# One root for two norms, and an earlier eviction: reordered norm factors in the two attentions of a fused kernel

## The chip, the core and the metric

The kernel runs on one core of a Trainium2 chip. The metric is the device time of one execution in microseconds (us). The engines are TensorE (PE, with its weight loads shown as PEld), VectorE (DVE), ScalarE (ACT), GpSimd (POOL) and SyncE (SP), which issues every DMA here. Each engine works through its own instructions in the order in which they were written, and waits on semaphores that the other engines raise.

## The reference

Two models run one behind the other on 256 tokens of width 1024, all in float32. The first model (two layers) ends with a norm, `_rms_norm(x, g_final)`. The second model begins with a norm of that result and has two layers: layer 0 mixes with plain causal attention (`moba_mixer`; with 256 tokens there is one block), layer 1 with latent attention (`mla_mixer`).

```
def rms_norm(x, g):
    y = xf * lax.rsqrt(jnp.mean(xf * xf, axis=-1, keepdims=True) + RMS_EPS)
    return (y * g).astype(x.dtype)
...
x = first_block(...)                      # ends with _rms_norm(x, g_final)
h = x
for i in range(DEPTH):                    # 0: moba_mixer, 1: mla_mixer
    hn = rms_norm(h, norm_mix[i])
    h = h + mix(hn)
    f = conv_ffn(rms_norm(h, norm_ffn[i]), ...)
    h = h + f
return rms_norm(h, norm_final)

def mla_mixer(xn, w_in, q_norm, w_uq, kv_norm, w_ukv, w_o, cos_r, sin_r):
    c = xn @ w_in                                         # 384 + 256 + 32 columns
    cq, ckv = rms_norm(c[..., :384], q_norm), rms_norm(c[..., 384:640], kv_norm)
    kr = c[..., 640:]                                     # one rotated key for all heads
    qf = (cq @ w_uq).reshape(B, S, 16, 96)
    kv = (ckv @ w_ukv).reshape(B, S, 16, 128)
    ...                                                   # rotate, causal softmax, weigh, @ w_o
```

## The kernel before

Activations lie feature by feature: 128 features on the partitions, 256 tokens along the free dimension, `X[:, k, 0:SEQ]` for k = 0 to 7. To keep float32 accuracy, each operand is split in a high part (`whi` of a weight, `OPH` of an activation) and a low rest (`wlo`, `OPL`), and every product is three matmuls (lines L421 to L423). A weight chunk of 1 MB is loaded by SP into one of three `raw` buffers, ACT makes its high part (L400, two halves), DVE its low part (L415, two halves). A job is a PSUM bank that PE fills and one engine evicts; each eviction is followed, on ACT and on DVE, by the split of the chunk three further on (`split_next`), and SP loads the next chunk when a low part is done.

The norms are not applied ahead of a product. Products are made of the raw activations times the gain, and the factor of a token (one over the root of its mean square) is multiplied in at eviction. `factor(0)` to `factor(3)` are four rows of 256 tokens in `KDUP`; `inverse_root` makes one on ACT as exp(-0.5 ln(x)) (L904 and L908). Square sums over all partitions come from a matmul with ones (L897, L852).

Both attentions are hand-written lists, `plan`: each engine walks through the same list and does its own part of each entry. In the first attention `F`, `A` and `V_` are PE's fill of a job, ACT's eviction and split, and DVE's split, of the jobs q0, k0, v0, q1, k1, q2, ... (two blocks of 128 features each); `mix0` holds the norm work. `Ra(i)`/`Rb(i)` rotate block pair i (0 to 3 are q0 to q3, 4 to 7 are k0 to k3): SP copies the pair with swapped rows by four DMAs (L2545), DVE multiplies the swapped copy by the sine (L2556), POOL the pair itself by the cosine (L2567), DVE adds (L2560). `s_(p)` are the scores of head pair p on PE (L1390), mask and maximum on DVE (L1432, L1435), exponentials on ACT (L1459); `n_(p)` inverts the sums on DVE (L1440) and multiplies on POOL (L1485); `t_(p)` turns the weights on PE (L1408), `w_(p)` weighs the values (L1417). The scores of all pairs use one pair of banks, so that scores p+1 wait for the exponentials of p.

In the second attention `L(0)` to `L(2)` are the three latent products, evicted by ACT (L2778); `M(...)` are norm entries; `K(i)`, `J(i)` and `V_(i)` are jobs of keys, queries and values, keys and queries evicted by DVE with their factor (L2821, L2802); `Ra`/`Rb` rotate with a matmul (L2491) and a table product on DVE (L2502), the cosine on POOL and the sum on DVE (L2507); `sc`, `mx`, `ex`, `n_` are as above, with the mask made on PE (L1401). `Z(name)` is DVE's share of a job's split, written apart. K and J jobs alternate between two banks: K(0), J(0), K(1), J(1), ... and L(2) stands in the bank of K(0).

The entries of the norms in the first attention are, in the old list: `(mix0, 0)` both square sums on PE, the two roots on ACT and the factor's products on DVE; `(mix0, 1)` the factor turned into columns (PE, L948); `(mix0, 2)` eight blocks of `X` times the final norm's factor on DVE (L3206).

Of the kernel before, what the change touches and what calls it, by code (L numbers as in the profile page):

```python
# [20 lines left out]
ALU = mybir.AluOpType  # L21
# [14 lines left out]
EPS = 1e-6  # L36
# [213 lines left out]
def program(nc, known, stream, first, con, gate_b, b_s, w_s, last_gain, out):  # L250

    with ExitStack() as ctx:
# [70 lines left out]
        def factor(i):  # L323
            return flat(KDUP[:])[:, SEQ * i:SEQ * (i + 1)]
# [2061 lines left out]
        class Jobs:  # L2386
# [773 lines left out]
        sum1 = PairedSquares("first_final")  # L3160
# [19 lines left out]

        def mix0_act(e):
            inverse_root(e, "first_final", factor(0), sum1.tot.mem[:, 0:SEQ], 1.0 / D, sum1.full, sum1.tot.read["act"])
            inverse_root(e, "norm_mix0", factor(1), factor(1), 1.0 / D, sum2.tot.read["dve"], ("mix0_log",))

        def mix0_dve(e):
            r = factor(1)
            for point in due(e, ("factor_made", "first_final"), sum2.full):
                e.wait_ge(*point)
            nc.vector.tensor_tensor(r, factor(0), factor(0), ALU.mult).then_inc(*raises(("mix0_squared",)))
            e.wait_ge(*when(("mix0_squared",)))  # L3190
            nc.vector.tensor_tensor(r, sum2.tot.mem[:, 0:SEQ], r, ALU.mult).then_inc(
                *raises(sum2.tot.read["dve"]))
            for point in due(e, ("factor_made", "norm_mix0")):
                e.wait_ge(*point)
            nc.vector.tensor_tensor(r, r, factor(0), ALU.mult).then_inc(*raises(("mix0_factor",)))
            e.wait_ge(*when(("mix0_factor",)))
            nc.vector.tensor_tensor(factor(2), con_("cos2"), factor(1), ALU.mult).then_inc(*raises(("moba_cos",)))
            nc.vector.tensor_tensor(factor(3), con_("sin2"), factor(1), ALU.mult).then_inc(*raises(("moba_sin",)))


        def x_normed(e):
            for k in range(KD):
                for point in due(e, op0.block(k), sum1.sq[k // 2].full, sum2.sq[k // 2].full, ("factor_made", "first_final")):
                    e.wait_ge(*point)
                x = x_block(k)
                nc.vector.scalar_tensor_tensor(x, x, vec("g_final", k), factor(0), ALU.mult,  # L3206
                                               ALU.mult).then_inc(*raises(("x_normed", k)))

        mix0 = Extra({0: lambda e: (sum1.add(e), sum2.add(e)),
                      1: lambda e: turn_factor("moba", fbank, factor(1), e, ("mix0_factor",))},  # L3210
                     {0: mix0_act}, {0: mix0_dve, 1: lambda e: take_columns("moba", fbank, 0, e), 2: x_normed})
# [16 lines left out]
        plan = [[(qkv_jobs, ("together", (qkv.at["q0"], qkv.at["k0"])))], A("q0"), V_("q0"), A("k0"), V_("k0"),  # L3228
                [(mix0, 0)], F("v0"), [(mix0, 1)], A("v0"), Ra(0), Ra(4), Rb(0), Rb(4), V_("v0"), [(mix0, 2)],
                F("q1"), A("q1"), s_(0), V_("q1"), n_(0),  # L3230
                F("k1"), A("k1"), s_(1), V_("k1"), n_(1),
                F("q2"), A("q2"), Ra(1), Ra(5), t_(0), Rb(1), Rb(5), V_("q2"),
                F("k2"), w_(0), A("k2"), s_(2), t_(1), V_("k2"), n_(2),
                F("q3"), w_(1), A("q3"), s_(3), Ra(2), Ra(6), Rb(2), Rb(6), V_("q3"), t_(2), n_(3),
# [56 lines left out]
        def latent_act(total, out):  # L3291
# [4 lines left out]
        KVF, KVC, QF, KEY, X1, A0, A1, A2, SX, KVS = range(10)  # L3296
# [5 lines left out]
                     {X1: mix1_dve, KVF: latent_dve(sumkv, factor(2)),  # L3302
# [7 lines left out]
        for j in mk + mv:  # L3310
# [219 lines left out]
```

## Time and profile before

| what | value |
|---|---|
| median of 3 runs | 1112.26 us (1111.94 to 1114.04) |
| the profiled execution's own time | 1110.76 us |
| its span, first to last instruction | 1108.9 us |
| mean granted TensorE clock | 0.999 of full speed |
| PE busy | 1074.7 us (97%) |
| DVE busy | 718.7 us (65%) |
| ACT busy | 592.5 us (53%) |
| POOL busy | 141.1 us (13%) |

The profiled execution lies 1.5 us under the median of the three runs, and 1.86 us of its time lie outside the span. The first attention's list runs from about 507 to 605 us of the span, the second's from about 817 to 905 us; between and behind them stand the two feed-forward stages.

### The profile page before, as it was taken

The numbers are of one execution on the slowest core, as the hardware profiler recorded it, in microseconds if no ns is written. First come the engines' busy times: TensorE is split into PE (matmuls) and PEld (weight loads), VectorE is DVE, ScalarE is ACT, GpSimd is POOL, SyncE is SP. The second block draws the span as 40 slices with busy tenths as digits, with TensorE's granted clock in tenths as the row PEclk, the third lists the DMA queues.
The fourth block names the chain that finished last, engine by engine and source line by source line (L and its number), as shares of the span: only waits on it lengthen the run. The fifth ranks groups of instructions, "written<-read, shape, count | busy, mean of one in ns | idle before, by whom it ended". The sixth has DMA issues, their size and how long they took to land.

```text
span 1108.9 us, 19862 instructions
## 1 busy us (share of the span) xinstructions
PE 1074.7 (97%) x8078; PEld 952.5 (86%) x8078; DVE 718.7 (65%) x1219; ACT 592.5 (53%) x981; POOL 141.1 (13%) x165
## 2 busy tenths in 40 slices
PE   9999999999999999899999999999989999999998
PEld 7877878656878898599889999999987799999997
DVE  4665566387463867876774686676676666676674
ACT  4552675555154657665564654444574555554454
POOL 0000010342020000613421100000015310000000
PEclk9999999999999999999999999999999999999999
DMA  9732121377413332054644355545543243645551
GB/s 385 295 121 79 68 76 39 131 270 246 154 39 114 138 137 79 1 190 150 213 134 137 129 197 191 208 166 190 187 158 112 81 148 116 228 157 185 205 191 43
DMA packets 25242, 168.77 MB, mean 152 GB/s; under 512 B 3264, under 2 KB 3264, under 8 KB 5312
## 3 DMA queue, kind: packets, MB, share of 16 engines
q1 hardware_dynamic: 25152, 167.51, 42.9%
q8 instruction: 64, 1.05, 0.4%
q14 instruction: 26, 0.21, 0.1%
HBM read 164.35 MB, written 1.05 MB: 149 GB/s over the span
## 4 chain that ended last, share of the span: by engine, by line
PE 86%; DVE 6%; ACT 4%; issue 2%; POOL 1%; DMA 1%; SPq 0%; DVEq 0%; ACTq 0%; POOLq 0%
PE bank L421 24%; PE bank L423 23%; PE bank L422 23%; DVE wlo L415 2%; ACT whi L400 2%; PE bank L1524 2%; PE bank L467 2%; PE bank L1390 2%; PE bank L1534 1%; PE bank L1544 1%; PE bank L1417 1%; PE bank L430 1%; PE bank L1408 1%; PE bank L1263 1%; DVE STAT L1567 1%
## 5 line engine op out<-in xcount | busy, mean ns | idle before, releaser
L421 PE MATMUL bank<-OPH,whi 128*128 128x256 f32 (+1 forms) x1700 | 516.8, 304 | 4.9 <-ACT AV L2778 2.7
L423 PE MATMUL bank<-OPH,wlo 128*128 128x256 f32 (+1 forms) x1700 | 508.4, 299 | 0.0
L422 PE MATMUL bank<-OPL,whi 128*128 128x256 f32 (+1 forms) x1700 | 508.4, 299 | 0.0
L415 DVE TENSOR_TENSOR wlo<-raw,whi 128x1024 fp32r<-128x1024 f32 (+1 forms) x256 | 305.7, 1236 | 107.8 <-ACT whi L400 107.4
L421 PEld LDWEIGHTS bank<-OPH,whi 128*128 128x128 f32 x1700 | 324.8, 191 | 23.3 <-issue 5.9
L422 PEld LDWEIGHTS bank<-OPL,whi 128*128 128x128 f32 x1700 | 325.0, 191 | 10.7 <-issue 1.2
L423 PEld LDWEIGHTS bank<-OPH,wlo 128*128 128x128 f32 x1700 | 324.9, 191 | 10.4
L400 ACT ACTIVATE whi<-raw 128x1024 fp32r<-128x1024 f32 (+1 forms) x256 | 255.9, 1050 | 88.3 <-PE bank L423 88.3
L421 PE MATMUL bank<-whi,OPH 128*128 128x256 f32 (+2 forms) x272 | 93.5, 344 | 2.6 <-DVE OPL L785 1.4
L422 PE MATMUL bank<-wlo,OPH 128*128 128x256 f32 (+2 forms) x272 | 91.1, 335 | 0.0
L423 PE MATMUL bank<-whi,OPL 128*128 128x256 f32 (+2 forms) x272 | 91.0, 335 | 0.0
L2686 ACT ACTIVATE TILE<-PROJ,FIRST 128x256 f32<-128x256 f32 x44 | 24.1, 594 | 84.1 <-DVE PROJ L2717 84.1
L1598 POOL TENSOR_TENSOR TILE<-TILE,STAT 128x512 f32<-128x512 f32 (+1 forms) x48 | 43.8, 935 | 121.1 <-DVE STAT L1589 121.1
L421 PEld LDWEIGHTS bank<-whi,OPH 128*128 128x128 f32 x272 | 51.5, 189 | 8.9 <-issue 2.8
L1124 ACT ACTIVATE PROJ<-bank 128x512 f32<-128x512 f32 x33 | 19.7, 597 | 72.3 <-PE bank L423 72.3
L2723 DVE SCALAR_TENSOR_TENSOR TILE<-PROJ,FIRST,TILE 128x256 f32<-128x256 f32 x88 | 38.8, 483 | 26.4 <-ACT TILE L2686 25.6
L422 PEld LDWEIGHTS bank<-wlo,OPH 128*128 128x128 f32 x272 | 51.5, 190 | 4.1 <-issue 0.2
L423 PEld LDWEIGHTS bank<-whi,OPL 128*128 128x128 f32 x272 | 51.5, 189 | 3.8
L888 POOL TENSOR_TENSOR TILE<-TILE 128x512 f32<-128x512 f32 x15 | 21.8, 1454 | 256.0 <-ACT TILE L880 255.2
L2697 ACT ACTIVATE OPH<-TILE 128x512 fp32r<-128x512 f32 x22 | 13.9, 632 | 62.2 <-DVE TILE L2738 62.2
L1577 ACT ACTIVATE TILE<-bank,STAT 128x512 f32<-128x512 f32 (+1 forms) x48 | 29.2, 612 | 33.0 <-DVE STAT L1567 33.0
L1485 POOL TENSOR_TENSOR TILE<-TILE,STAT 128x128 f32<-128x128 f32 x64 | 36.6, 602 | 74.5 <-DVE STAT L1440 74.5
(281 smaller groups left out, 1150.5 us busy)
## 6 DMA issues: line engine op xcount, KB each, us to landing
raw<-in_stream SPq DMA_DIRECT2D x143, 1024.0 KB, 4.8
PROJ<-in_stream SPq DMA_DIRECT2D x5, 1024.0 KB, 18.2
raw<-in_stream SPq DMA_DIRECT2D x4, 1056.0 KB, 9.4
PROJ<-PROJ SPq DMA_DIRECT2D x32, 64.0 KB, 4.2
FIRST<-in_first SPq DMA_DIRECT2D x1, 1248.0 KB, 6.1
C<-in_con SPq DMA_DIRECT2D x1, 1157.5 KB, 7.3
FIRST<-in_first SPq DMA_DIRECT2D x1, 1024.0 KB, 8.1
out<-PROJ SPq DMA_DIRECT2D x4, 256.0 KB, 2.1
```

The costliest lines, as they stand in the source:

```text
L400: nc.scalar.activation(c.w[0][:, part], c.raw[:, part], ACT.Copy).then_inc(*raises(c.hi[h]))
L415: nc.vector.tensor_tensor(c.w[1][:, part], c.raw[:, part], c.w[0][:, part].bitcast(F32), ALU.subtract).then_inc(*raises(c.lo[h]))
L421: nc.tensor.matmul(out, w[0], x[0], start=start, stop=False, skip_group_check=skip)
L422: nc.tensor.matmul(out, w[0], x[1], start=False, stop=False, skip_group_check=skip)
L423: return nc.tensor.matmul(out, w[1], x[0], start=False, stop=stop, skip_group_check=skip)
L467: mm = nc.tensor.matmul(row.mem[32 * j:32 * j + 32, 256 * n:256 * (n + 1)], COND[:, 2 * k:2 * k + 32], c.raw[:, k * 256:(k + 1) * 256], st ...
L1390: mm = nc.tensor.matmul(self.S[p][r].mem[:, at:at + n], q[:, b * P:(b + 1) * P], k[:, 0:n], start=i == 0 and b == 0, stop=i == len(pairs_) ...
L1485: nc.gpsimd.tensor_tensor(x, x, STAT[:, p, 1, i:i + 1].broadcast_to([P, n]), ALU.mult).then_inc(*raises(("p_normed", self.name, p, r) if b ...
L1577: nc.scalar.activation(self.E[j][r].mem[:, 0:n], self.S[j][r].mem[:, 0:n], ACT.Exp, bias=STAT[:, j % 8, 0, r:r + 1], accum_out=STAT[:, j % ...
L1598: nc.gpsimd.tensor_tensor(x, x, STAT[:, j % 8, 1, r:r + 1].broadcast_to([P, n]), ALU.mult).then_inc(*raises(("p_normed", self.name, j, r)))
L2686: nc.scalar.activation(t1[c].mem[:, b * SEQ:(b + 1) * SEQ], pad[c % 2][:, b, 2:SEQ + 2], ACT.Identity, bias=vec("conv_b", 22 * l + j + b), ...
L2723: ins = nc.vector.scalar_tensor_tensor(x, pad[c % 2][:, b, tap:tap + SEQ], vec("conv_w", 66 * l + 22 * tap + j + b), x, ALU.mult, ALU.add)
```

## The change

In the first attention the second norm's factor is made straight from the two square sums. Before, it was made in steps: root of the first sum, its square times the second sum (DVE), a second root, times the first. Now DVE makes `sum1*EPS/D + EPS*EPS` and adds `sum2/D`, and ACT takes one root; that is the whole product of both factors. The final norm's own factor, which only the update of `X` needs, is taken later (entry `XR`), and the update of `X` is split into four entries of two blocks (`XN`).

In the second attention the third latent is evicted ahead of the key factor's root, its split is a separate entry behind that root, the operand of its two blocks and their squares (`A2`) come in between, the query sum (`QF`) and the shared key move ahead of the factor's columns (`KVC`), which now stand behind the fill of K(1), and `Z("K3")` moves from behind J(2) to behind the maximum of pair 1.

```
 class Jobs.step:
                 if what == "low" and who == "dve":
                     self.product.split_next(e, who, self.product.jobs[i])
+                if what == "evict":
+                    self.product.empty_bank(e, who, self.product.jobs[i], ahead=False)
+                if what == "split":
+                    self.product.split_next(e, who, self.product.jobs[i])
...
-        sum1 = PairedSquares("first_final")
+        sum1 = PairedSquares("first_final", ("act", "dve"))
...
+        def final_factor(e):
+            inverse_root(e, "first_final", factor(0), sum1.tot.mem[:, 0:SEQ], 1.0 / D, sum1.full, sum1.tot.read["act"])
+
+        def mix0_sum(e):
+            for point in due(e, sum1.full, sum2.full):
+                e.wait_ge(*point)
+            nc.vector.tensor_scalar(factor(1), sum1.tot.mem[:, 0:SEQ], EPS / D, EPS * EPS, ALU.mult,
+                                    ALU.add).then_inc(*raises(sum1.tot.read["dve"]))
+            for point in due(e, sum1.tot.read["dve"]):
+                e.wait_ge(*point)
+            nc.vector.scalar_tensor_tensor(factor(1), sum2.tot.mem[:, 0:SEQ], 1.0 / D, factor(1), ALU.mult,
+                                           ALU.add).then_inc(*raises(sum2.tot.read["dve"]))
+
         def mix0_act(e):
-            inverse_root(e, "first_final", factor(0), sum1.tot.mem[:, 0:SEQ], 1.0 / D, sum1.full, sum1.tot.read["act"])
-            inverse_root(e, "norm_mix0", factor(1), factor(1), 1.0 / D, sum2.tot.read["dve"], ("mix0_log",))
-
-        def mix0_dve(e):
-            r = factor(1)
-            for point in due(e, ("factor_made", "first_final"), sum2.full):
-                e.wait_ge(*point)
-            nc.vector.tensor_tensor(r, factor(0), factor(0), ALU.mult).then_inc(*raises(("mix0_squared",)))
-            e.wait_ge(*when(("mix0_squared",)))
-            nc.vector.tensor_tensor(r, sum2.tot.mem[:, 0:SEQ], r, ALU.mult).then_inc(
-                *raises(sum2.tot.read["dve"]))
+            inverse_root(e, "norm_mix0", factor(1), factor(1), None, sum2.tot.read["dve"], ("mix0_log",))
+
+        def mix0_tables(e):
             for point in due(e, ("factor_made", "norm_mix0")):
                 e.wait_ge(*point)
-            nc.vector.tensor_tensor(r, r, factor(0), ALU.mult).then_inc(*raises(("mix0_factor",)))
-            e.wait_ge(*when(("mix0_factor",)))
             nc.vector.tensor_tensor(factor(2), con_("cos2"), factor(1), ALU.mult).then_inc(*raises(("moba_cos",)))
             nc.vector.tensor_tensor(factor(3), con_("sin2"), factor(1), ALU.mult).then_inc(*raises(("moba_sin",)))
...
-        def x_normed(e):
-            for k in range(KD):
+        def x_normed(e, i):
+            for k in (2 * i, 2 * i + 1):
...
-        plan = [[(qkv_jobs, ("together", (qkv.at["q0"], qkv.at["k0"])))], A("q0"), V_("q0"), A("k0"), V_("k0"),
-                [(mix0, 0)], F("v0"), [(mix0, 1)], A("v0"), Ra(0), Ra(4), Rb(0), Rb(4), V_("v0"), [(mix0, 2)],
+        M = lambda i: [(mix0, i)]
+        plan = [[(qkv_jobs, ("together", (qkv.at["q0"], qkv.at["k0"])))], A("q0"), V_("q0"), M(SUM), A("k0"), V_("k0"), M(ROOT), F("v0"), M(COL), A("v0"), Ra(0), Ra(4), Rb(0), Rb(4), V_("v0"), M(XR),
                 F("q1"), A("q1"), s_(0), V_("q1"), n_(0),
-                F("k1"), A("k1"), s_(1), V_("k1"), n_(1),
-                F("q2"), A("q2"), Ra(1), Ra(5), t_(0), Rb(1), Rb(5), V_("q2"),
-                F("k2"), w_(0), A("k2"), s_(2), t_(1), V_("k2"), n_(2),
-                F("q3"), w_(1), A("q3"), s_(3), Ra(2), Ra(6), Rb(2), Rb(6), V_("q3"), t_(2), n_(3),
+                F("k1"), A("k1"), s_(1), V_("k1"), n_(1), M(XN[0]),
+                F("q2"), A("q2"), Ra(1), Ra(5), t_(0), Rb(1), Rb(5), V_("q2"), M(XN[1]),
+                F("k2"), w_(0), A("k2"), s_(2), t_(1), V_("k2"), n_(2), M(XN[2]),
+                F("q3"), w_(1), A("q3"), s_(3), Ra(2), Ra(6), Rb(2), Rb(6), V_("q3"), t_(2), n_(3), M(XN[3]),
                 F("k3"), A("k3"), s_(4), t_(3), V_("k3"), n_(4),
...
-                     {X1: mix1_dve, KVF: latent_dve(sumkv, factor(2)),
+                     {X1: mix1_dve, KVD: latent_dve(sumkv, factor(2)),
...
+        L2_out, L2_split = ([(Jobs(la), (what, 2))] for what in ("evict", "split"))
-        plan = [..., M(X1), L(2)[:1], M(KVS), M(KVF), L(2)[1:], M(A2), K(0), M(KVC), M(QF), M(KEY), J(0), Ra(0), K(1),
+        plan = [..., M(X1), L(2)[:1], M(KVS), L2_out, M(KVD), M(A2), M(KVF), L2_split, K(0), M(QF), M(KEY), J(0), K(1)[:1], M(KVC), Ra(0), K(1)[1:],
                 Rb(0), J(1),
-                sc(0), mx(0), ex(0), K(2), Ra(1), K(3), Rb(1), n_(0), J(2), Z("K3"),
-                sc(1), mx(1), ex(1), J(3), n_(1), Z("Q2"),
+                sc(0), mx(0), ex(0), K(2), Ra(1), K(3), Rb(1), n_(0), J(2),
+                sc(1), mx(1), Z("K3"), ex(1), J(3), n_(1), Z("Q2"),
```

(The two lines of the second list are cut at their start, where nothing changes.) Behind the change the same code stands 4 to 10 lines lower, so L2556 becomes L2560, L2560 becomes L2564, L3206 becomes L3212, L3287 becomes L3296, L2821 becomes L2825 and L2802 becomes L2806.

What DVE does in the first attention from the split of q1's chunk to the first mask and maximum stood in this order (`KDUP` holds the factors, `FIRST` holds `X`, `C` the rotation tables, `PROJ` the queries and keys):

```order
L415 TENSOR_TENSOR wlo<-raw,whi 128x1024 x6
L3189 TENSOR_TENSOR KDUP<-KDUP 128x256
L3191 TENSOR_TENSOR KDUP<-bank,KDUP 128x256
L3195 TENSOR_TENSOR KDUP<-KDUP 128x256
L3197 TENSOR_TENSOR KDUP<-C,KDUP 128x256
L3198 TENSOR_TENSOR KDUP<-C,KDUP 128x256
L955 COPY VA<-bank 128x2
L2556 TENSOR_TENSOR PROJ<-PROJ,KDUP 128x512 x2
L2560 TENSOR_TENSOR PROJ<-PROJ 128x512 x2
L415 TENSOR_TENSOR wlo<-raw,whi 128x1024 x2
L3206 SCALAR_TENSOR_TENSOR FIRST<-FIRST,KDUP 128x256 x8
L1432 TENSOR_TENSOR bank<-bank,C 128x4x128
```

And with the change:

```order
L415 TENSOR_TENSOR wlo<-raw,whi 128x1024 x4
L3191 TENSOR_SCALAR KDUP<-bank 128x256
L3195 SCALAR_TENSOR_TENSOR KDUP<-bank,KDUP 128x256
L415 TENSOR_TENSOR wlo<-raw,whi 128x1024 x2
L3204 TENSOR_TENSOR KDUP<-C,KDUP 128x256
L3205 TENSOR_TENSOR KDUP<-C,KDUP 128x256
L955 COPY VA<-bank 128x2
L2560 TENSOR_TENSOR PROJ<-PROJ,KDUP 128x512 x2
L2564 TENSOR_TENSOR PROJ<-PROJ 128x512 x2
L415 TENSOR_TENSOR wlo<-raw,whi 128x1024 x2
L1432 TENSOR_TENSOR bank<-bank,C 128x4x128
```

The factor's three products became two instructions that stand before the last split, and the eight updates of `X` are gone from ahead of the mask; two of them each now stand behind the reciprocals of pairs 1, 2 and 3 and behind the split at q2.

On ACT in the second attention, from the root of the layer's own norm (the first two rows) to the root of the query factor (the last two), the order was:

```order
L908 ACTIVATE KDUP<-KDUP 128x256
L904 ACTIVATE KDUP<-KDUP 128x256
L908 ACTIVATE KDUP<-KDUP 128x256
L2778 ACTIVATE AV<-bank0 128x256 x2
L400 ACTIVATE whi1<-raw2 128x1024 x2
L843 ACTIVATE TILE2<-AV 128x256 x2
L921 ACTIVATE OPH<-AV,FIRST 128x256 x2
L904 ACTIVATE KDUP<-KDUP 128x256
L908 ACTIVATE KDUP<-KDUP 128x256
```

And with the change:

```order
L908 ACTIVATE KDUP<-KDUP 128x256
L2782 ACTIVATE AV<-bank0 128x256 x2
L843 ACTIVATE TILE2<-AV 128x256 x2
L921 ACTIVATE OPH<-AV,FIRST 128x256 x2
L904 ACTIVATE KDUP<-KDUP 128x256
L908 ACTIVATE KDUP<-KDUP 128x256
L400 ACTIVATE whi1<-raw2 128x1024 x2
L904 ACTIVATE KDUP<-KDUP 128x256
L908 ACTIVATE KDUP<-KDUP 128x256
```

The third latent's eviction (L2778, now L2782), its squares and its operand moved ahead of the key factor's root, and the split moved behind it.

On DVE in the second attention, from the key factor's sum (first row) to the maximum of pair 2, two pieces changed. Before:

```order
L3287 SCALAR_TENSOR_TENSOR KDUP<-bank6,KDUP 128x256
L415 TENSOR_TENSOR wlo1<-raw2,whi1 128x1024 x2
L932 SCALAR_TENSOR_TENSOR OPL<-AV,FIRST,OPH 128x256 x2
L2821 TENSOR_TENSOR PROJ<-bank0,KDUP 128x512
L955 COPY VA<-bank4 128x2
...
L2802 SCALAR_TENSOR_TENSOR PROJ<-bank0,KDUP 128x256
L415 TENSOR_TENSOR wlo2<-raw0,whi2 128x1024 x2
L1435 TENSOR_REDUCE STAT<-bank2 128x2 x2
L2802 SCALAR_TENSOR_TENSOR PROJ<-bank0,KDUP 128x512
```

And with the change:

```order
L3296 SCALAR_TENSOR_TENSOR KDUP<-bank6,KDUP 128x256
L932 SCALAR_TENSOR_TENSOR OPL<-AV,FIRST,OPH 128x256 x2
L415 TENSOR_TENSOR wlo1<-raw2,whi1 128x1024 x2
L2825 TENSOR_TENSOR PROJ<-bank0,KDUP 128x512
...
L2806 SCALAR_TENSOR_TENSOR PROJ<-bank0,KDUP 128x256
L1435 TENSOR_REDUCE STAT<-bank2 128x2 x2
L415 TENSOR_TENSOR wlo2<-raw0,whi2 128x1024 x2
L2806 SCALAR_TENSOR_TENSOR PROJ<-bank0,KDUP 128x512
```

The low rest of the third latent's operand (L932) now stands ahead of the split, K(0)'s eviction (L2821) still behind both, and the maximum of pair 1 (L1435) ahead of the split of K(3) instead of behind it.

## Rows read from the trace of the kernel before

**Rows 1.** The profile's page: busy time and its share of the span, by engine.

```profile
PE 1074.7 (97%) x8078; PEld 952.5 (86%) x8078; DVE 718.7 (65%) x1219; ACT 592.5 (53%) x981; POOL 141.1 (13%) x165
```

**Rows 2.** PE's waits, 505 to 565 us: total, times, longest us.

```profile
PE bank L1390 <- ACT TILE L1459: 2.1, 1, 2.1
...
PE bank L1408 <- POOL TILE L1485: 0.7, 2, 0.4
```

**Rows 3.** The same view, 815 to 900 us.

```profile
PE bank L421 <- ACT AV L2778: 2.7, 1, 2.7
...
PE bank L852 <- ACT TILE L843: 0.4, 1, 0.4
```

**Rows 4.** Busy time by window behind the second attention; length, PE, PEld, DVE, ACT, POOL, clock, DMA.

```profile
898.00:1104.00 206.00, 205.60 (x1478) 194.65 (x1476) 138.45 (x176) 104.45 (x138) 5.16 (x4) 1.00 0.46 161
```

**Rows 5.** Timeline: splits, columns of the first factor, a factor's sum and root (start, duration, idle before).

```profile
508.09 4.74 DVE L415 TENSOR_TENSOR wlo<-raw,whi 128x1024 fp32r<-128x1024 f32 x4 [1.93 <-ACT whi L400]
...
515.12 0.33 PE L948 MATMUL bank<-FIRST,KDUP 128*128 128x128 f32 x1 [1.43 <-DVE KDUP L3195]
...
825.28 0.42 DVE L3287 SCALAR_TENSOR_TENSOR KDUP<-bank,KDUP 128x256 f32<-128x256 f32 x1
825.74 0.42 ACT L904 ACTIVATE KDUP<-KDUP 128x256 f32<-128x256 f32 x1 [1.03 <-DVE KDUP L3287]
```

**Rows 6.** Timeline: k0's swapped copy, its sine product, the first scores.

```profile
510.90 2.61 SPq L2545 DMA_DIRECT2D PROJ<-PROJ  x4
...
518.69 0.69 DVE L2556 TENSOR_TENSOR PROJ<-PROJ,KDUP 128x512 f32<-128x512 f32 x1 [2.00 <-DMA PROJ<-PROJ]
...
521.79 0.38 PE L1390 MATMUL bank<-PROJ 64*128 64x128 f32 x2 [0.48 <-DVE PROJ L2560]
```

**Rows 7.** Timeline: the eight updates of X.

```profile
523.88 3.24 DVE L3206 SCALAR_TENSOR_TENSOR FIRST<-FIRST,KDUP 128x256 f32<-128x256 f32 x8
```

**Rows 8.** Timeline of POOL: a cosine product beside DVE, two alone, pair 3's norm.

```profile
538.21 1.76 POOL L2567 TENSOR_TENSOR PROJ<-PROJ,KDUP 128x512 f32<-128x512 f32 x1
...
551.87 2.51 POOL L2567 TENSOR_TENSOR PROJ<-PROJ,KDUP 128x512 f32<-128x512 f32 x2
...
560.63 1.90 POOL L1485 TENSOR_TENSOR TILE<-TILE,STAT 128x128 f32<-128x128 f32 x4 [6.25 <-DVE STAT L1440]
```

**Rows 9.** Timeline: the second attention from the third latent's eviction to the first scores.

```profile
826.51 0.64 ACT L2778 ACTIVATE AV<-bank 128x256 f32<-128x256 f32 x2
...
828.93 0.71 ACT L843 ACTIVATE TILE<-AV 128x256 f32<-128x256 f32 x2
829.54 0.90 ACT L921 ACTIVATE OPH<-AV,FIRST 128x256 fp32r<-128x256 f32 x2
...
828.22 2.36 DVE L415 TENSOR_TENSOR wlo<-raw,whi 128x1024 fp32r<-128x1024 f32 x2 [2.52 <-ACT whi L400]
...
831.29 0.68 DVE L2821 TENSOR_TENSOR PROJ<-bank,KDUP 128x512 f32<-128x512 f32 x1
...
834.38 0.48 PE L2491 MATMUL bank<-PROJ,C 128*128 128x256 f32 x1 [0.79 <-DVE PROJ L2802]
...
838.60 0.38 PE L1390 MATMUL bank<-PROJ 64*128 64x128 f32 x2
```

**Rows 10.** Timeline: scores of pairs 1 and 3, and what DVE does between.

```profile
845.56 2.81 DVE L415 TENSOR_TENSOR wlo<-raw,whi 128x1024 fp32r<-128x1024 f32 x2
846.82 0.39 PE L1401 MATMUL bank<-MASKS 128*128 128x256 f32 x1
...
851.25 0.38 PE L1390 MATMUL bank<-PROJ 64*128 64x128 f32 x2 [1.77 <-ACT TILE L1459]
851.24 2.55 DVE L415 TENSOR_TENSOR wlo<-raw,whi 128x1024 fp32r<-128x1024 f32 x2
853.71 1.01 DVE L1435 TENSOR_REDUCE STAT<-bank 128x2 f32<-128x256 f32 x2
...
857.25 0.38 PE L1390 MATMUL bank<-PROJ 64*128 64x128 f32 x2
```

More of the change, by code:

```diff
@@ L3207, in x_normed @@
                                                ALU.mult).then_inc(*raises(("x_normed", k)))
-        mix0 = Extra({0: lambda e: (sum1.add(e), sum2.add(e)),
-                      1: lambda e: turn_factor("moba", fbank, factor(1), e, ("mix0_factor",))},
-                     {0: mix0_act}, {0: mix0_dve, 1: lambda e: take_columns("moba", fbank, 0, e), 2: x_normed})
+        SUM, ROOT, COL, XN, XR = 0, 1, 2, range(3, 7), 7
+        mix0 = Extra({SUM: lambda e: (sum1.add(e), sum2.add(e)),
+                      COL: lambda e: turn_factor("moba", fbank, factor(1), e, ("factor_made", "norm_mix0"))},
+                     {ROOT: mix0_act, XR: final_factor},
+                     {SUM: mix0_sum, ROOT: mix0_tables, COL: lambda e: take_columns("moba", fbank, 0, e),
+                      **{XN[i]: lambda e, i=i: x_normed(e, i) for i in range(4)}})
         rt = swap_by_dma("moba", 8, lambda i: qkv.qk[:, 2 * i:2 * i + 2, :], factor(2), factor(3),
@@ L3295, in program @@
                 latent_operand((sumq, opq, (0, 1)))]
-        KVF, KVC, QF, KEY, X1, A0, A1, A2, SX, KVS = range(10)
+        KVF, KVC, QF, KEY, X1, A0, A1, A2, SX, KVS, KVD = range(11)
         mix1 = Extra({KVC: lambda e: turn_factor("mla", fbank2, factor(2), e, ("factor_made", "kv_norm")),
@@ L3340, in program @@
         W = lambda i, ks: [(beside, (i, ks))]
-        plan = [[(Jobs(la), ("together", (0, 1)))], M(SX), L(0)[1:], M(A0), L(1)[1:], M(A1), M(X1), L(2)[:1], M(KVS), M(KVF), L(2)[1:], M(A2), K(0), M(KVC), M(QF), M(KEY), J(0), Ra(0), K(1),
+        L2_out, L2_split = ([(Jobs(la), (what, 2))] for what in ("evict", "split"))
+        plan = [[(Jobs(la), ("together", (0, 1)))], M(SX), L(0)[1:], M(A0), L(1)[1:], M(A1), M(X1), L(2)[:1], M(KVS), L2_out, M(KVD), M(A2), M(KVF), L2_split, K(0), M(QF), M(KEY), J(0), K(1)[:1], M(KVC), Ra(0), K(1)[1:],
                 Rb(0), J(1),
-                sc(0), mx(0), ex(0), K(2), Ra(1), K(3), Rb(1), n_(0), J(2), Z("K3"),
-                sc(1), mx(1), ex(1), J(3), n_(1), Z("Q2"),
+                sc(0), mx(0), ex(0), K(2), Ra(1), K(3), Rb(1), n_(0), J(2),
+                sc(1), mx(1), Z("K3"), ex(1), J(3), n_(1), Z("Q2"),
                 sc(2), mx(2), ex(2), tu(0), tk(0), Ra(2), V_(0), n_(2), Rb(2), V_(1),
```

## The prediction

> **What bounds the kernel now.** I first read the busy times on the page: PE works in 97% of the span, the next engine, DVE, in 65% [rows 1]. So a change that takes no matmul away can win only where PE waits, about 34 us in all. I then asked PE's waits for the two stretches that the diff touches. In the first attention PE waits 2.1 us for the exponentials of pair 0 and 0.7 us for POOL's normed weights of pair 3 [rows 2]. In the second it waits 2.7 us for the eviction of the third latent and 0.4 us for the query's squares [rows 3]. Four more waits, read one by one in the timeline, come below at their places. Last I asked whether time won there reaches the end: behind the second attention PE is busy in 205.60 of 206.00 us [rows 4], so a shift passes through whole. For each wait the reader should ask what comes next to hold PE once it is gone.
>
> **First attention, the factor.** PE has filled v0 and wants the columns at 515.12 - 1.43 = 513.7, and waits 1.43 us [rows 5]. Of DVE's four low halves from 508.09 to 512.83 [rows 5] the first chunk takes half, 2.37 us, to 510.46. There the two new sums stand, 0.42 us each with a short gap [rows 5], so they end at 511.4; one root on ACT, two instructions of 0.42 us [rows 5], ends at 512.3. The second chunk follows on DVE to 513.8. The columns no longer wait: 1.4 us won at this place.
>
> But PE's next work, q1, takes the same time, and the first scores then come 1.4 us sooner to a wait that they had already. They need the rotated k0, and this needs the swapped copy, which SP issues from 510.90 on, behind q1's low part, the one that still ends at 510.46. DVE took it up at 518.69, after 2.00 us in which it waited for the DMA alone, and the scores began at 521.79, 3.1 us later, 0.48 us after PE was free for them [rows 6]. In these 3.1 us stand the same sine product, POOL's cosine product and two additions as before. Nothing on this chain is made earlier, so the scores start at 521.8 again and the wait grows from 0.5 to 1.9 us. Net: 0. Bounds: 0, or up to 1.4 us if the copy lands earlier. I take 0, since the row names the DMA.
>
> **First attention, the updates of X.** Eight updates, 3.24 us, stood between the split and pair 0's mask [rows 7]; with the maximum and the exponentials behind them PE waited 2.1 us [rows 2]. Without them the exponentials end 3.2 us earlier, so the wait is gone with 1.1 us to spare: +2.1. The updates come back as four entries of 0.81 us. DVE is busy in 65% of the span [rows 1], and most of these entries fall where it waited for a DMA or for PE; without this cover they would cost 3.24 us together. The last one stands behind pair 3's reciprocal, exactly while POOL makes the four products (1.90 us from 560.63, [rows 8]) on which PE already waits 0.7 us [rows 2]. An update reads two operands from SBUF, like the rotation's products, and a POOL product beside those took 1.76 us, where two alone took 2.51, or 1.26 each [rows 8]. So 0.5 us were lost beside some 0.7 us of DVE work (the sine product of [rows 6]). Two updates can cost between 0 and their whole 0.81 us; I take half, -0.4.
>
> The Trainium skill's page "SBUF — State Buffer" (section "Who interferes with whom") says that a DVE instruction with two SBUF inputs and a GpSimd instruction that reads SBUF exclude each other, each for its whole length. By that rule the loss would be the full 0.8 us and the sum 3.7 us instead of 4.1; the row above agrees in kind, but shows less than a whole instruction lost.
>
> **Second attention, up to the first scores.** ACT stood idle 1.03 us until 825.74 for the key factor's sum, then made the root [rows 5], then the eviction (0.64 us from 826.51), and PE started K(0) at 827.2, when that was done [rows 9]. Now the eviction starts when ACT is free, at 825.74 - 1.03 = 824.7, and ends at 825.35: K(0) starts 1.8 us sooner. The squares (0.71 us) and the operand (0.90 us, both [rows 9]) follow at once, to 826.95, which removes the 0.4 us wait [rows 3]; the root ends at 827.8 and only then the split begins, 0.65 us later than before (827.15). So DVE's low parts move from 828.22 to 828.9 and end at 831.2 (2.36 us), and K(0)'s eviction, 0.68 us behind them, ends at 831.9 as before [rows 9].
>
> That is the new wait. K(1) takes K(0)'s bank. PE took from 827.2 to 834.38 - 0.79 = 833.6 for K(0), the columns, the query sum, the key and J(0) [rows 9], 6.4 us with 0.4 us of waiting; without the columns (about 0.3 us, [rows 5]) and the wait this is 5.7, so PE is at K(1) at 831.1 and waits 0.8 us. K(1) and the columns take 1.55 and 0.3 us (the rotation, K(1) and J(1) took 4.2 us from 834.38 to 838.60 for 32 instructions, 0.13 us each) and end at 833.75. Behind K(0)'s eviction on DVE come the query sum, the key's product, and after ACT's root J(0)'s eviction: 831.9 + 0.42 + 0.84 + 0.7 = 833.9. The rotation waits 0.15 instead of 0.79 us [rows 9] and the first scores start at 833.9 + 2.7 = 836.6 instead of 838.60: +2.0. Bounds: +3.9 if none of the three waits came back, +1.0 if the split is a further 1 us late, since everything behind it on DVE, and PE's K(1), rotation and J(1), move with it one to one.
>
> **Second attention, pairs 1 and 2.** The mask of pair 1 begins at 846.82 (two matmuls, to 847.3), but DVE was in the split until 845.56 + 2.81 = 848.4 [rows 10]. The maximum now starts 0.95 us sooner, and so do the exponentials; the scores of pair 2 wait 0.9 instead of 1.77 us [rows 10]. The split then runs 848.4 to 850.7, J(3)'s eviction (0.69 us) to 851.4, the next split, 2.55 us [rows 10], to 853.9: the maximum of pair 2, formerly at 853.71, starts 0.2 us later although PE is 0.9 us ahead. From the end of a maximum (848.4 + 1.0) to the next scores at 851.25 it took 1.9 us; so a maximum that ends at 854.9 gives them at 856.8, and the scores of pair 3 start 0.4 us sooner than at 857.25 [rows 10]. Of 0.9 us 0.4 stays. Bounds: 0 and 0.9.
>
> **Sum.** 0 + 2.1 - 0.4 + 2.0 + 0.4 = 4.1 us. Against the profiled execution's own 1110.76 us that is 1106.7. The median of the runs shown is 1.5 us above that execution, and a new median is forecast from it: 1112.26 - 4.1 = **1108.2 us**.
>
> **Rivals.** (1) *The key's copy lands earlier and the factor's 1.4 us stay.* For it: the copy stands in the queue behind a weight load, and a copy can be delayed by what moves beside it. Against it: both are issued when they were. 1112.26 - 5.5 = 1106.8. (2) *DVE gives back more in the second attention.* The two splits that moved on DVE make K(1) and pair 3 wait longer: +1.0 and 0 instead of 2.0 and 0.4, which leaves 2.7: 1109.6. For it: the new order puts 2.36 us ahead of K(0)'s eviction with no idle time left. Against it: both were worked out from rows. (3) *The updates come back.* Each of the four entries delays the next mask by its 0.81 us, or POOL by as much, and PE waits for it: 4.1 + 0.4 - 3.24 = 1.3 us left, 1111.0, not to be told from no change. For it: three of the four stand beside POOL's norm. Against it: only pair 3's weights were waited for. (4) *Slower: the split ahead of K(0)'s eviction waits for its chunk.* The price is one to one from the point where K(0)'s eviction ends after 831.9; it decides where it ends over 4.1 us later, at 836.0, and 6.5 us late gives 1112.26 + 2.4 = 1114.7. For it: nothing behind the split on DVE can pass it. Against it: the old split's wait was put down to ACT, not to a load [rows 9], and it now comes 0.65 us later.
>
> **Numbers.** The forecast has a chance of 0.53, rival 1 0.14, rival 2 0.20, rival 3 0.10, rival 4 0.03. Faster by over 0.2% (2.2 us, about what can be told from no change) are the forecast and rivals 1 and 2: 0.87; the same 0.10; slower 0.03. The range reaches past rival 1 with the bounds of its own terms and past rival 2 with the 0.8 us of the updates: 1106.0 to 1110.2. The three runs lie 2.1 us apart, which it takes in.
>
> **What will show it.** Right: in the changed profile no wait ahead of the columns, one of about 1.9 us ahead of the first scores with DVE held by the DMA, none ahead of pair 1's scores, about 1.1 us on POOL at pair 3; in the second attention 0.8 us ahead of K(0), 0.8 us at K(1) for DVE's L2825, and two waits of 0.9 and 0.5 us at the scores of pairs 2 and 3. Wrong: a key copy that lands before 518, a wait at K(1) over 2 us, or new waits on POOL at pairs 1 and 2.

## The result: 7.3 us faster, more than the waits account for

The changed kernel takes 1105.37 us (median of 4 runs, 1104.47 to 1108.01), the kernel before 1112.64 us beside it (1111.94 to 1114.04). The ratio is 0.9939, with a 95% interval of 0.9921 to 0.9956: faster by 4.9 to 8.8 us. The forecast was 4.1 us less and a median of 1108.2; its range of 1106.0 to 1110.2 does not hold the result.

The profiled execution of the changed kernel is the slowest of the four, 1108.01 us (span 1106.2), only 2.75 us below the profiled one of before. So two questions stand apart: whether the waits went as forecast, and why the timed medians are further apart than any sum of waits. The busy line first, as [rows 1]:

```profile
PE 1075.9 (97%) x8078; PEld 953.7 (86%) x8078; DVE 717.8 (65%) x1218; ACT 592.3 (54%) x981; POOL 140.1 (13%) x165
```

PE has the same 8078 matmuls, and 1.2 us more busy time. Less waiting, but the matmuls themselves took longer somewhere. PE's waits of the changed kernel in the first attention (505 to 605 us), then in the second (817 to 905 us), answering to [rows 2, 3]:

```profile
PE bank L1390 <- DVE PROJ L2564: 2.4, 1, 2.4
PE bank L1408 <- POOL TILE L1485: 1.1, 2, 0.7
...
PE bank L1390 <- ACT TILE L1459: 1.2, 2, 0.9
PE bank L1390 <- DVE PROJ L2806: 0.8, 1, 0.8
PE bank L421 <- DVE PROJ L2825: 0.8, 1, 0.8
PE bank L421 <- ACT AV L2782: 0.8, 1, 0.8
```

The waits for the factor's columns and for pair 0's exponentials are gone, the one for the rotated key has grown, K(0) waits 0.8 instead of 2.7, and K(1) waits 0.8 for DVE's L2825: each is the wait that the prediction named. The timeline of the first attention, as [rows 5, 6], the updates beside pair 3's norm, as [rows 8], and the second attention, as [rows 9, 10]:

```profile
510.26 0.42 DVE L3191 TENSOR_SCALAR KDUP<-bank 128x256 f32<-128x256 f32 x1
510.71 0.42 DVE L3195 SCALAR_TENSOR_TENSOR KDUP<-bank,KDUP 128x256 f32<-128x256 f32 x1
...
511.62 0.42 ACT L908 ACTIVATE KDUP<-KDUP 128x256 f32<-128x256 f32 x1
...
513.44 0.38 PE L948 MATMUL bank<-FIRST,KDUP 128*128 128x128 f32 x2
...
518.94 0.69 DVE L2560 TENSOR_TENSOR PROJ<-PROJ,KDUP 128x512 f32<-128x512 f32 x1 [4.04 <-DMA PROJ<-PROJ]
...
522.01 1.41 PE L1390 MATMUL bank<-PROJ 64*128 64x128 f32 x8 [2.44 <-DVE PROJ L2564]
...
560.22 2.23 POOL L1485 TENSOR_TENSOR TILE<-TILE,STAT 128x128 f32<-128x128 f32 x4 [5.60 <-DVE STAT L1440]
560.06 0.99 DVE L3212 SCALAR_TENSOR_TENSOR FIRST<-FIRST,KDUP 128x256 f32<-128x256 f32 x2
...
825.23 0.39 PE L421 MATMUL bank<-OPH,whi 128*128 128x256 f32 x1 [0.78 <-ACT AV L2782]
...
828.57 2.36 DVE L415 TENSOR_TENSOR wlo<-raw,whi 128x1024 fp32r<-128x1024 f32 x2 [1.25 <-ACT whi L400]
...
831.58 0.39 PE L421 MATMUL bank<-OPH,whi 128*128 128x256 f32 x1 [0.78 <-DVE PROJ L2825]
...
848.19 0.93 PE L1390 MATMUL bank<-PROJ 64*128 64x128 f32 x8 [0.93 <-ACT TILE L1459]
...
854.52 0.93 PE L1390 MATMUL bank<-PROJ 64*128 64x128 f32 x8 [0.28 <-ACT TILE L1459]
```

One row does not fit: the first scores took 1.41 us for eight matmuls, where the later ones take 0.93. Busy time by window around it (length, PE busy and instructions, granted clock, DMA share, GB/s):

```profile
518.00:522.00 4.00, 1.57 (x14) 1.00 0.24 95
522.31:525.72 3.41, 3.41 (x19) 0.50 0.19 24
526.00:530.00 4.00, 4.00 (x35) 1.00 0.90 306
```

Behind the 2.44 us wait PE ran at half the clock, 1.2 instead of 2.4 GHz, for 3.41 us: 19 instructions in it, and 35 in the next 4 us. The first attention had won 1.2 us in waits and lost about as much here, so PE reaches the wait for K(0) in the second attention only 0.1 us sooner than before (824.45 against 824.53). I call such a stretch a fall of the clock below. The profiled execution of before had none.

### The profile page after: what moved, and what is told of

It is laid out like the page before. It is cut to its first block, busy times and chain, and to the rows that moved or that the text cites. A ratio compares the mean times of both kernels' runs of the same rounds, so it can differ in the third digit from the quotient of the medians.

```text
span 1106.2 us, 19864 instructions
## 1 busy us (share of the span) xinstructions
PE 1075.9 (97%) x8078; PEld 953.7 (86%) x8078; DVE 717.8 (65%) x1218; ACT 592.3 (54%) x981; POOL 140.1 (13%) x165
## 3 DMA queue, kind: packets, MB, share of 16 engines
q8 instruction: 64, 1.05, 0.4%
HBM read 164.35 MB, written 1.05 MB: 150 GB/s over the span
## 4 chain that ended last, share of the span: by engine, by line
PE 85%; DVE 5%; ACT 5%; issue 2%; POOL 1%; DMA 1%; SPq 0%; DVEq 0%; ACTq 0%; POOLq 0%
PE bank L421 24%; PE bank L423 23%; PE bank L422 23%; DVE wlo L415 2%; PE bank L1390 2%; PE bank L467 2%; ACT whi L400 2%; PE bank L1524 2%; PE bank L1534 1%; PE bank L1544 1%; PE bank L1417 1%; PE bank L430 1%; PE bank L1408 1%; PE bank L1263 1%; ACT TILE L1577 1%
```

## Experiments

Medians in us; the clock is the mean granted clock over the timed runs; the ratio is to the kernel before beside it. Every one of the 13 traces also has 0.1 to 3.4 us at 0.50 at its end, behind PE's last matmul: this costs PE nothing and takes up to 0.0015 off a mean clock, so a run at 0.999 can be one without any fall.

| kernel | runs | median | mean clock | ratio (95%) |
|---|---|---|---|---|
| before, beside the others | 56 | 1112.03 | 0.9964 | 1 |
| changed, first timing | 4 | 1105.37 | 0.9990 | 0.9939 (0.9921 to 0.9956) |
| first_only | 8 | 1110.06 | 0.9966 | 0.9981 (0.9971 to 0.9991) |
| second_only | 5 | 1108.27 | 0.9982 | 0.9963 (0.9951 to 0.9976) |
| before_again | 11 | 1112.45 | 0.9966 | 0.9995 (0.9984 to 1.0006) |
| after_again | 5 | 1105.87 | 0.9988 | 0.9944 (0.9930 to 0.9958) |
| waits_filled | 12 | 1110.96 | 0.9989 | 0.9994 (0.9984 to 1.0003) |
| swap_early | 6 | 1103.64 | 0.9995 | 0.9928 (0.9914 to 0.9941) |
| xn_later | 6 | 1107.03 | 0.9972 | 0.9954 (0.9936 to 0.9972) |
| k0_first | 6 | 1104.39 | 0.9983 | 0.9940 (0.9924 to 0.9956) |
| swap_late | 12 | 1110.89 | 0.9961 | 0.9989 (0.9979 to 0.9999) |
| late_filled | 9 | 1109.20 | 0.9990 | 0.9976 (0.9966 to 0.9985) |
| all_three | 5 | 1102.52 | 0.9992 | 0.9915 (0.9903 to 0.9926) |

My theory: each long wait of PE costs its length, and in some executions also a fall of the clock behind it; the timed runs of before hold about two such falls, the changed kernel's fewer. The rival: the sum of the waits, 4 us, is all, and the rest of the 7.3 is chance.

**The parts alone, and both kernels again.** first_only keeps the second attention's plan of before, second_only the first attention's code of before; before_again and after_again have no edit. In first_only, against the changed kernel:

```diff
-L(2)[:1], M(KVS), L2_out, M(KVD), M(A2), M(KVF), L2_split, K(0), M(QF), M(KEY), J(0), K(1)[:1], M(KVC), Ra(0), K(1)[1:],
+L(2)[:1], M(KVS), M(KVF), L(2)[1:], M(A2), K(0), M(KVC), M(QF), M(KEY), J(0), Ra(0), K(1),
...
-sc(1), mx(1), Z("K3"), ex(1), J(3), n_(1), Z("Q2"),
+Z("K3"), sc(1), mx(1), ex(1), J(3), n_(1), Z("Q2"),
```

> The kernel before with the edits of the first attention alone. By the places (sum of the waits seen in the two profiles): the factor's 1.43 us is gone but the wait for the rotated key grows from 0.5 to about 2.4, the wait for pair 0's exponentials (2.1) is gone, pair 3 waits 0.3 us more: 1.2 to 1.4 us below the kernel before, that is a ratio near 0.999. By the clock theory (a long wait of PE is sometimes followed by a stretch at a lower granted clock, which costs as much again, in some executions and not in others): the kernel before pays for two waits here and the edited one for one, so the median falls by 2 to 4 us, and some of the timed runs are 1 to 2 us apart from others. By the rival that the 7.3 us of the first timing are mostly chance: 1.3 us again.

> The kernel before with the edits of the second attention alone. By the places: the waits of 2.7, 0.4, 0.8 and 1.8 us become 0.8, 0, 0.1 and 0.9, with 0.8 new at K(1) and 0.3 new at pair 2 or 3: 2.6 us below the kernel before, a ratio near 0.9976. By the clock theory the 2.7 us wait ahead of K(0) takes the clock with it in some executions of the kernel before, so the gain is 3 to 5 us. By chance alone: 2.6 us.

> The kernel before, unchanged: a second trace of it and the size of chance. Ratio 1.000 within 0.002. By the clock theory its granted clock may now fall below 1.00 behind one of its long waits (the 2.1 us in the first attention or the 2.7 us in the second), at a place where the first trace shows 1.00; by the rival the traces are alike to a few tenths of a microsecond.

> The changed kernel, unchanged. By the places: 4.0 us below the kernel before (ratio 0.9964) where the clock holds at 1.00 behind the 2.4 us wait for the rotated key, 2.6 us below (0.9976) where it falls as in its first trace. By the clock theory the timed ratio comes out below 0.9955 again (5 to 7 us), because the kernel before pays a fallen clock oftener; if the first timing was chance, 0.9960 to 0.9976.

Measured: 2.1 us (1.0 to 3.2) for the first attention, 4.1 us (2.7 to 5.5) for the second, 6.2 us (4.7 to 7.8) for both, and nothing for before against itself. The parts add up. Unchanged again, the changed kernel's ratio (0.9930 to 0.9958) lies below the 0.9964 of the waits, so the first timing was no chance. The first part's interval holds the 1.3 us of its waits as well as the 2 us from which the clock theory began; its mean clock did not rise (0.9966, as before). The second part raised the mean clock to 0.998 and won 1.5 us more than its 2.65 us of waits, though its interval begins at 2.7. Falls in the trace of first_only, and then in the second trace of the kernel before, behind the wait of 1.77 us that ended at 850.89 there (windows as above):

```profile
522.15:525.56 3.41, 3.41 (x17) 0.50 0.31 43
825.93:829.34 3.41, 2.93 (x13) 0.50 0.44 183
853.24:856.65 3.41, 3.41 (x14) 0.50 0.58 173
```

```profile
848.00:851.00 3.00, 1.23 (x12) 1.00 0.60 191
853.07:856.48 3.41, 3.41 (x13) 0.50 0.54 178
```

The first of the three stood behind a 1.87 us wait for the rotated key, the second began in the 2.66 us wait of K(0), the third 2 us behind the 1.77 us wait of pair 2. The first trace of before has the last two of these waits (2.67 and 1.77 us) and no fall. So it is a matter of the execution, and an execution's trace doesn't tell the median. The trace of second_only has its one fall at 271.63, behind a wait of 1.55 us in the first model, which no edit touches; the other twelve traces have the same wait and no fall there.

The trace of after_again shows something else. DVE's sine product and the first scores, as in the changed kernel's rows above:

```profile
517.10 0.69 DVE L2560 TENSOR_TENSOR PROJ<-PROJ,KDUP 128x512 f32<-128x512 f32 x1 [2.72 <-DMA PROJ<-PROJ]
...
520.20 0.93 PE L1390 MATMUL bank<-PROJ 64*128 64x128 f32 x8 [1.15 <-DVE PROJ L2564]
```

Here DVE had the key's copy 1.8 us sooner (0.5 of it since all of this execution ran 0.5 us ahead), the wait was 1.15 us, and no fall followed. In five traces with the new first attention and the copy issued where the change issues it, this wait was 1.15, 1.42, 1.87, 2.44 and 2.50 us; falls followed the last three.

**Is it the waiting?** waits_filled is the kernel before with idle matmuls in four of its waits, made by the helper `keep_clock` that it uses in the first model already; here three of the four:

```diff
+FILL = {("moba", 1): 8, ("mla", 2): 7}
...
+if (self.name, p) in FILL:
+    keep_clock(e, self.T[0][0].mem, FILL[self.name, p], self.T[0][0].empty)
...
+FILLED: lambda e: keep_clock(e, fbank2.mem, 10, fbank2.empty)
```

> The kernel before with matmuls of ones by ones added in four of PE's waits (5 ahead of the factor's columns, 8 ahead of pair 1's scores in the first attention, 10 ahead of K(0) and 7 ahead of pair 2's scores in the second), into banks that are overwritten later; no wait is removed and PE has 30 matmuls more. They leave the results as they are. Clock theory (PE's clock falls to 0.50 for 3.4 us behind a long wait, in some executions, and each fall costs about 1.7 us): the falls behind these four places go away, the mean clock rises from 0.996 to 0.998 or 0.999, and the median falls by 1.5 to 3 us although nothing is saved (ratio 0.9975 to 0.9985). Rival, the falls come at random wherever PE waits or not: ratio 1.000, mean clock 0.996. Second rival, the matmuls themselves delay what waits behind them: 0.3 to 1.5 us slower.

The mean clock rose from 0.9964 to 0.9989, with nothing else done than to keep PE busy. That speaks against falls at random. But the median fell only 0.7 us (1.8 less to 0.3 more), where 1.5 to 3 were expected, and zero lies inside the interval. The profiled execution of it shows what little waiting was left:

```profile
PE bank L1395 <- DVE PROJ L2565: 0.8, 1, 0.8
...
PE bank L1395 <- ACT TILE L1464: 0.3, 1, 0.3
PE bank L950 <- DVE KDUP L3200: 0.3, 1, 0.3
```

so the added matmuls delayed nothing there. Nor did they later: neither this trace nor the first one of before has a fall, and from the first scores (521.43 and 521.79) to the start of the last matmul (1102.84 and 1103.21) both take 581.4 us. The pair of late copies asks the same at one place, behind a wait made longer. swap_late, against the changed kernel, and late_filled, against swap_late:

```diff
-if c.i in swap_before:
-    rt.swap(sp, swap_before[c.i])
+if c.i in swap_before and swap_before[c.i] != 4:
+    rt.swap(sp, swap_before[c.i])
+if swap_before.get(c.i - 1) == 4:
+    rt.swap(sp, 4)
```

```diff
+if self.name == "moba" and p == 0:
+    keep_clock(e, self.T[0][0].mem, 20, self.T[0][0].empty)
```

> The changed kernel with the swapped copy of k0 issued one weight load later, so that the wait for the rotated key grows. By the places: the copy is issued from 514 on and lands 3 to 4 us later than in the changed kernel, near 522, so the scores wait 5 to 6 us instead of 1.2 to 2.4 and the kernel is 3 to 4 us slower than the changed one (1108.5 to 1110, ratio to the kernel before 0.997 to 0.999). By the clock theory nearly every execution also has a fall of the clock behind this wait, of 3.4 or 6.8 us at 0.50: 1 to 3 us more, 1110 to 1112, mean clock 0.997 or less.

> The kernel of the run before this one (late copy) with 20 matmuls of ones by ones, 4.3 us at 0.215 each, in the long wait ahead of the first scores, into a bank that is overwritten later. The wait for the copy is as long, but PE works in most of it. By the clock theory the fall behind it goes, the mean clock is 0.999 again, and the median lies 1 to 3 us below that of the late copy alone. By the rival (the falls come at random, or cost nothing since PE waits anyway): the same median within 0.5 us.

With the same copy, the kernel with 20 useless matmuls was 1.7 us faster (1110.89 to 1109.20), and its mean clock was 0.9990 instead of 0.9961. The intervals of the two ratios overlap by 0.0006, so the size of the gain is not sharp. The windows, first of swap_late, then of late_filled, whose copy even landed 1.8 us later than in the other's trace:

```profile
519.00:523.00 4.00, 0.04 (x2) 1.00 0.00 1
523.39:526.80 3.41, 3.41 (x18) 0.50 0.26 36
```

```profile
519.00:524.70 5.70, 4.45 (x40) 1.00 0.03 9
525.00:528.41 3.41, 3.41 (x31) 1.00 0.21 26
```

18 instructions against 31 in the same 3.41 us, behind a wait in which PE stood still or worked. late_filled began its first scores 1.76 us later than swap_late (524.72 and 522.96) and its last matmul 0.22 us later (1101.66 and 1101.44), so the fall cost swap_late 1.5 us. The expected size of swap_late's wait was too large: 4.2 us, not 5 to 6, since the later copy landed 0.9 us later only.

**Three edits that follow from the new waits.** swap_early issues k0's copy right behind q0's, xn_later moves the last updates of X, k0_first moves K(0)'s eviction:

```diff
-if c.i in swap_before:
-    rt.swap(sp, swap_before[c.i])
+if c.i in swap_before and swap_before[c.i] != 4:
+    rt.swap(sp, swap_before[c.i])
+if swap_before.get(c.i) == 0:
+    rt.swap(sp, 4)
```

```diff
-t_(2), n_(3), M(XN[3]), F("k3"), A("k3"), s_(4), t_(3), V_("k3"), n_(4),
+t_(2), n_(3), F("k3"), A("k3"), s_(4), t_(3), V_("k3"), n_(4), M(XN[3]),
```

```diff
-M(KVF), L2_split, K(0), M(QF)
+M(KVF), K(0), L2_split, M(QF)
```

> The changed kernel with the swapped copy of k0 issued right behind that of q0, ahead of the weight load that stood between them. By the places: the copy lands before 515, the rotation follows the sine table at 514.1, and the first scores wait no more: the 1.2 to 2.4 us wait is gone, which is 1.2 to 2.4 us below the changed kernel. By the clock theory also the falls behind this wait go, another 0.5 us in the median: ratio to the kernel before 0.9920 to 0.9930. If the copy is not what the scores wait for (the rival that the additions on DVE or POOL's product end last): no change from 0.994.

> The changed kernel with the last two updates of X moved from behind pair 3's reciprocal to behind pair 4's, where DVE waits for PE anyway. If DVE's updates slow POOL's products beside them: POOL's four products of pair 3 take 1.9 us again instead of 2.2, PE's wait there falls from 0.68 to 0.35 us, those of pair 4 take longer without being waited for: 0.3 us, too little for the clock to tell, so the trace decides. If POOL was late for another reason, the wait stays 0.68.

> The changed kernel with DVE's eviction of K(0) ahead of the low parts of the next two chunks in place of behind them. By the rows after: factor at 827.5, so the eviction is done at 828.2 and the low parts, which wait for ACT until 828.6 anyway, are not delayed; the 0.78 us wait at K(1) is gone, and of it 0.3 comes back at the rotation, which waits for J(0)'s eviction: first scores 0.45 us earlier, 0.3 to 0.8 us in all. Rival: the low parts are what the chain hangs on, and the rotation gives all back: 0.

swap_early: as expected (0.9928, for 0.9920 to 0.9930). DVE takes up both sine products at once and the first scores wait for nothing; six runs lie within 0.9 us, with a clock of 0.999 or 1.000:

```profile
513.50 2.40 DVE L2560 TENSOR_TENSOR PROJ<-PROJ,KDUP 128x512 f32<-128x512 f32 x2
...
518.79 0.38 PE L1390 MATMUL bank<-PROJ 64*128 64x128 f32 x2
```

xn_later: the trace decides. POOL's four products of pair 3 take 1.90 us again, those of pair 4, now beside the updates, 2.24, and PE waits 0.35 instead of 0.69:

```profile
561.15 1.90 POOL L1485 TENSOR_TENSOR TILE<-TILE,STAT 128x128 f32<-128x128 f32 x4 [5.61 <-DVE STAT L1440]
566.16 2.24 POOL L1485 TENSOR_TENSOR TILE<-TILE,STAT 128x128 f32<-128x128 f32 x4 [3.11 <-DVE STAT L1440]
...
562.18 0.55 PE L1408 MATMUL bank<-FIRST,TILE 128*128 128x128 f32 x3 [0.35 <-POOL TILE L1485]
...
565.99 1.00 DVE L3212 SCALAR_TENSOR_TENSOR FIRST<-FIRST,KDUP 128x256 f32<-128x256 f32 x2
```

Its time, 1107.03, is no verdict on that edit: its clock was the lowest of the changed kernels with the copy in its place (0.9972), and its trace has a 2.50 us wait for the key and 6.8 us at half clock.

k0_first: the wait at K(1) is gone, and the rotation waits 0.54 us for J(0)'s eviction in its place:

```profile
824.42 0.69 DVE L2825 TENSOR_TENSOR PROJ<-bank,KDUP 128x512 f32<-128x512 f32 x1 [0.27 <-ACT KDUP L908]
825.37 2.36 DVE L415 TENSOR_TENSOR wlo<-raw,whi 128x1024 fp32r<-128x1024 f32 x2 [0.25 <-ACT whi L400]
...
829.82 0.70 PE L2495 MATMUL bank<-PROJ,C 128*128 128x256 f32 x2 [0.54 <-DVE PROJ L2806]
```

From K(0)'s start to the first scores it is 10.5 us (822.06 to 832.60) instead of 11.15 (825.23 to 836.38): 0.6 us, which the timed runs (0.9940, against 0.9944 for after_again) can't tell from nothing. Together:

> The changed kernel with three edits together: k0's swapped copy ahead of the weight load, the last two updates of X behind pair 4's reciprocal, and K(0)'s eviction ahead of the low parts on DVE. By the sum of the places seen alone: 0 us of wait ahead of the first scores, 0.36 instead of 0.69 at pair 3, 0.54 at the rotation instead of 0.78 at K(1) and 0.1 at the rotation; 0.6 us below the early copy alone, 1103.0 us, ratio to the kernel before 0.991 to 0.993. If one of the edits takes back another's gain (DVE's order in the first attention moved by 1.5 us against POOL's), 1103.6 or more.

1102.52 us, five runs within 0.5 us, 9.5 us (8.2 to 10.8) below the kernel before and the best here. Its waits in the first attention are down to one line of 0.7 us in two parts:

```profile
PE bank L1408 <- POOL TILE L1485: 0.7, 2, 0.4
```

## Why the prediction was wrong, point by point

**The places were right.** The columns came at 513.44 with no wait; the first scores waited 2.44, 1.15 or something between, where 1.9 was forecast; the wait for pair 0's exponentials went whole; pair 3 cost 0.34 us for a forecast 0.4. In the second attention K(0) started 0.1 us sooner than forecast, K(1) waited 0.78 (0.8), the rotation 0.12 (0.15), the scores of pairs 2 and 3 0.93 and 0.28 (0.9 and 0.5). From PE's arrival at K(0)'s wait to the first scores it was 11.93 us (824.45 to 836.38) instead of 14.07 (824.53 to 838.60), 2.1 for a forecast 2.0; pair 3's scores stood 2.65 us sooner for a forecast 2.4. All of PE's idle time up to its last matmul, with 1.05 us ahead of the first one, sums to 24.98 us instead of 28.91 in the first pair of traces, and to 23.67 instead of 28.80 in the second: 3.9 and 5.1 for 4.1. The second pair has 1.3 more because the key's copy landed earlier in after_again.

**The step that failed** is in the sum: "The median of the runs shown is 1.5 us above that execution, and a new median is forecast from it". I carried the 1.5 us over as if it were a constant, and left out of the sum what the clock would do. The runs show that a median lies above an execution without falls mainly by the falls of the clock, of which the profiled execution happened to have none, and that the changed kernel has fewer. Among the 56 runs of before only five had a mean clock of 0.999, with a median of 1109.26; the median clock was 0.996. Of the nine runs of the changed kernel six had 0.999 or more, with a median of 1105.37. At the same clock the two are 3.9 us apart, which is the sum of the terms. The rest, 1112.03 - 1109.26 = 2.8 us in before and 0.5 in the changed kernel (all nine: 1105.87), is what the sum left out. Over the 56 runs a line through time against clock falls by 1.02 us for each 0.001 of clock, so the 0.0024 between the kernels' mean clocks stand for 2.5 us: 3.9 + 2.5 = 6.4, for 6.2 and 7.3 measured. The clock is not all of the 1.5 us: the profiled execution of before took 1110.76 without a fall, where those five runs took 1109.16 to 1110.23.

**The price of a fall** can be read from traces, where two executions of one kernel differ by one. The first pair is after and after_again: their first scores, right behind the wait, stood at 522.01 and 520.20, and these are their last matmuls:

```profile
1100.48 0.39 PE L423 MATMUL bank<-whi,OPL 128*128 128x512 f32 x1
```

```profile
1097.13 0.39 PE L423 MATMUL bank<-whi,OPL 128*128 128x512 f32 x1
```

The second pair is before_again, with pair 2's scores and the last matmul, and before, whose scores stood at 851.25 [rows 10], with the last matmul:

```profile
850.89 0.93 PE L1390 MATMUL bank<-PROJ 64*128 64x128 f32 x8 [1.77 <-ACT TILE L1459]
...
1104.48 0.39 PE L423 MATMUL bank<-whi,OPL 128*128 128x512 f32 x1
```

```profile
1103.21 0.39 PE L423 MATMUL bank<-whi,OPL 128*128 128x512 f32 x1
```

The same matmuls took 578.47 us with the fall and 576.93 without, and 253.59 and 251.96: a fall of 3.41 us cost 1.54 and 1.63 us, a little under half its length, and nothing of that came back. Half of 3.41 us is 0.0015 of the mean clock of 1110 us, so this price is 1.0 to 1.1 us for each 0.001, and the 1.02 of the line needs no other cause.

The two traces without a fall, before and after_again, end 6.1 us apart. 0.6 us of it is there ahead of the first attention, where both kernels are the same (one matmul at 508.74 and 508.12), 1.3 us is the earlier copy (a wait of 1.15 instead of 2.44), and 4.2 us are left for the edits with the late copy, where 4.1 was forecast.

**Which edits brought it.** By the mean clocks, the clock came back with the second attention (0.9966 to 0.9982 alone), where waits of 2.7 and 1.8 us became 0.8 and 0.9. The first attention alone swapped a 2.1 us wait for one of up to 2.5, and its mean clock did not rise.

**The rivals.** Rival 1, an earlier copy, happens in part of the executions, as the bounds of that term allowed: in after_again the copy was there at 517.08, before the 518 that the prediction named as a sign of being wrong, and the term put at 0 was worth 0.8 us (a wait of 1.15 instead of 1.9); in the first trace, with 2.44, it was worth -0.5. Rivals 2, 3 and 4 did not occur. (The upper end of the range, 1110.2, lies 0.6 us above rival 2's 1109.6, where the prediction names 0.8; nothing hangs on it.) Of the rule of the Trainium skill's page "SBUF — State Buffer" (section "Who interferes with whom") that DVE's updates and POOL's products exclude each other for their whole length, the traces show the kind and not the size: beside two updates of 0.99 us POOL's four products took 0.33 us longer (2.23 instead of the 1.90 in xn_later).

**What stays open.** First, why the matmuls in the waits won less than the clock that they gave back: waits_filled raised it by 0.0025 and won 0.7 us, where the line gives 2.5, and late_filled won 1.7 us for 0.0029, where it gives 3.0. Their traces show no delay by the added matmuls that would account for it. Second, how the excess over the sum divides between fewer falls and earlier copies: of the five traces with the copy in its place the two with the shortest waits for the key have no fall there and the three others have one, so that the two go together, and no run here separates them.

## What to carry to other kernels

Before a sum of waits is set against a median, look at the granted clock of every timed run: if it differs from that of the profiled execution, part of the median is the clock, and it can go with the waits. Where a long wait of PE can't be removed, idle matmuls into a free bank may win something back (1.7 us in the late pair, 0.7 us, not clear of zero, in the kernel before). A transfer that a chain waits for belongs ahead of the loads that nobody wants yet: moving one copy past one load was worth about 2 us (2.2 by the medians against after_again, 1.8 by the ratios), the largest single edit after the change itself.

## What the runs showed of the hardware

Ahead of PE's last matmul the 13 traces show eight falls, all at 0.50, seven of 3.41 us and one of 6.83. Each began in or behind a wait of 1.55 to 4.16 us, and waits as long came without one: the first trace of before has 2.67, 2.09 and 1.77 us and no fall. A fall of 3.41 us cost 1.54 and 1.63 us. The Trainium skill's page "TensorE: Matmul & The Clock Gate" (section "HAM oscillation — how this bites in real kernels") describes this half clock behind waits for data; the traces agree with 0.50. A 64 KB copy issued at the same point behind a 1 MB load landed 5.0 to 6.0 us after its issue (512.10 to 517.08, 512.94 to 518.92), and 2.3 us when issued ahead of the load (510.68 to 513.00).
